# Query weights read once, and the projection and the expert gathers in one block

### What does this kernel compute?

```python
h = h + jnp.concatenate([ya, yb, yc], axis=-1) @ w_out[i]
h = h + peer(rmsnorm(h, g_ffn[i]), w_q[i], sub_keys[i], expert_u[i], expert_v[i])
...
q = (nf @ w_q).reshape(t, PEER_HEADS, D_KEY)
q1, q2 = q[..., : D_KEY // 2], q[..., D_KEY // 2:]
s1 = jnp.einsum("thd,hkd->thk", q1, sub_keys[:, 0])
s2 = jnp.einsum("thd,hkd->thk", q2, sub_keys[:, 1])
v1, i1 = lax.top_k(s1, TOPK)
v2, i2 = lax.top_k(s2, TOPK)
cand = (v1[..., :, None] + v2[..., None, :]).reshape(t, PEER_HEADS, TOPK * TOPK)
vals, ci = lax.top_k(cand, TOPK)
...
ug = expert_u[ib]
act = jax.nn.gelu(jnp.einsum("td,tkd->tk", xb, ug)) * gb
vg = expert_v[ib]
return jnp.einsum("tk,tkd->td", act, vg)
```

### What was edited?

The projection, which was a loop, is cut into parts (product, turn, square, add, scale, out) that the engines call one by one, and its block and that of the gathers become one; the mixer's own instructions move into functions with nothing else altered. `w_q` is loaded once: half heads 0 to 7 are computed for tile 0 ahead of the loop (two of them in the midst of the projection, with the search of the first head), and for tiles 1 to 3 and then half heads 8 to 15 for all four tiles (512 columns) among the first pairs, one step every three halves of a pair. One head instead of two is searched ahead of the loop. The first gathers wait for the projection's weights in their places. Token rows of tile 0 are copied by ScalarE on the chip; those of the others are loaded once and copied to the second half by ScalarE.

```diff
-        chunks += 2 * [cols(t["w_q"][0], c) for c in (0, 512, 1024, 1536)]
-        C_IN, C_OUT, C_Q, C_Q2 = 0, 5, 7, 11
+        chunks += [cols(t["w_q"][0], c) for c in (0, 512, 1024, 1536)]
+        C_IN, C_OUT, C_Q = 0, 5, 7
         place = [(3, 0)[(i - C_Q) % 2] if i >= C_Q else i % 4 for i in range(len(chunks))]
         nth = [place[0:i + 1].count(place[i]) for i in range(len(chunks))]
...
+                self.pe = steps("pe", [x for p, t in (((0, 0), None), ((0, 1), None), ((1, 0), 0), ((1, 1), None), ((2, 0), 1), ((2, 1), None),
+                                                      ((3, 0), 2), ((3, 1), 3))
+                                       for x in [("p",) + p] + ([] if t is None else [("t", t, 0), ("t", t, 1)])])
+                dvl = [("add", 0, 0), ("add", 0, 1), ("rstd", 0), ("scale", 0), ("add", 1, 0), ("out", 0, 0), ("out", 0, 1), ("add", 1, 1)]
+                dvl += [("rstd", 1), ("scale", 1), ("add", 2, 0), ("out", 1, 0), ("out", 1, 1), ("add", 2, 1), ("rstd", 2), ("scale", 2)]
+                dvl += [("add", 3, 0), ("out", 2, 0), ("out", 2, 1), ("add", 3, 1), ("rstd", 3), ("scale", 3), ("out", 3, 0), ("out", 3, 1)]
+                self.dv = steps("dve", dvl)
...
+            def product(self, eng, i, n):
+                if i == 0:
+                    wait_chunk(eng, self.c0 + n)
+                if i == 3:
+                    eng.wait_ge(dve_done, self.dv["out", 1, 1])
+                for k in range(KD):
+                    mm = nc.tensor.matmul(bank[:, self.sums[i][n], :], self.src[:, k, i * P:(i + 1) * P],
+                                          chunk_view(self.c0 + n)[:, k, :], start=k == 0, stop=k == KD - 1)
+                mm.then_inc(pe_done, 1)
+
+            def turn(self, eng, i):
+                eng.wait_ge(dve_done, self.dv["scale", i])
                 for n in range(2):
...
+                    for k in range(4):
+                        kk = 4 * n + k
+                        mm = nc.tensor.transpose(bank[:, self.turns[i][n], k * P:(k + 1) * P], self.rows[:, i, kk * P:(kk + 1) * P], ident)
+                    mm.then_inc(pe_done, 1)
+
...
-        later = region(0, 3 * HH * NK).rearrange("p (t g k) -> p t g k", t=3, g=HH)
-        first = region(6144, HH * NK).rearrange("p (g k) -> p g k", g=HH)
-        qT = [region(10240 + i * 3 * P, 3 * P) for i in range(2)]
+        scores = region(0, NT * HH * NK).rearrange("p (t g k) -> p t g k", t=NT, g=HH)
+        qT = [region(10240 + i * S, S) for i in range(2)]
+        AHEAD = HH // 2
+        STEPS_Q = [(g, 0, 1) for g in range(AHEAD)] + [(g, 1, NT) for g in range(AHEAD)] + [(g, 0, NT) for g in range(AHEAD, HH)]
+        N_Q = len(STEPS_Q)
+
+        def scored_by(tt, g):
+            return 1 + next(i for i, (g_, t0, t1) in enumerate(STEPS_Q) if g_ == g and t0 <= tt < t1)
+
+        def row_of(tt):
+            return (tt + NT - 1) % NT
         o = 11264
         kv = region(o, 2 * TOPK).rearrange("p (two k) -> p two k", two=2)
...
-        START = [("head", 0, 0), ("head", 0, 1), ("gates", 0, 0, 2)]
+        START = [("head", 0, 0), ("gates", 0, 0, 1)]
         REST = []
         for tt in range(NT):
-            batches_of = [((0, 2), (2, 4), (4, 6), (6, 8)), ((0, 2), (2, 4), (4, 8)), ((0, 4), (4, 8)), ((0, 4), (4, 8))][tt]
+            batches_of = [((0, 1), (1, 2), (2, 4), (4, 6), (6, 8)), ((0, 2), (2, 4), (4, 8)), ((0, 4), (4, 8)), ((0, 4), (4, 8))][tt]
...
-            return min(ALL_STEPS, -(-ALL_STEPS * n // (HEAD_EVERY * N_HEADS)))
+            return min(ALL_STEPS, -(-ALL_STEPS * n // (HEAD_EVERY * (N_HEADS - 1))))
...
-        EARLY, LATE, TURN = (0, 1, 2, 3, 4, 5), (6, 7, 8, 2, 3, 4, 0, 1), 98
+        EARLY, LATE, TURN = (4, 0, 1, 2, 3, 5), (6, 7, 8, 1, 2, 3, 4, 0), 98
...
-        def q_at(g):
-            return 2 + 5 * g // 2
         q_pairs = {}
-        for g in range(HH):
-            for pair, what in ((q_at(g), "q0"), (q_at(g) + 1, "q1"), (q_at(g) + 2, "copy_q"), (q_at(g) + 3, "s"), (q_at(g) + 4, "copy_s")):
-                q_pairs.setdefault(pair, []).append((what, g))
+        for i in range(AHEAD, N_Q):
+            for j, what in enumerate(("q", "copy_q", "s", "copy_s")):
+                q_pairs.setdefault(1 + 3 * (i - AHEAD) // 2 + j, []).append((what, i))
...
-        def load_twice(sp, tt):
+        def load_once(sp, tt):
             for g in range(2):
-                for lo in range(2):
-                    sp.dma_start(twice[tt % 2][lo * HALF:(lo + 1) * HALF, g, :],
-                                 xn_dram[tt * P + g * HALF:tt * P + (g + 1) * HALF, :]).then_inc(rows_twice[tt % 2], 16)
+                sp.dma_start(twice[tt % 2][0:HALF, g, :], xn_dram[tt * P + g * HALF:tt * P + (g + 1) * HALF, :])\
+                  .then_inc(rows_once[tt % 2], 16)
+
+        def copy_first_rows(g, lo):
+            nc.scalar.activation(twice[0][lo * HALF:(lo + 1) * HALF, g, :], rows[g * HALF:(g + 1) * HALF, 0, :], ACT.Copy)\
+              .then_inc(rows_twice, 1)
+
+        def copy_twice(eng, tt):
+            eng.wait_ge(rows_once[tt % 2], 32 * ((tt + 1) // 2))
+            nc.scalar.activation(twice[tt % 2][HALF:P, :, :], twice[tt % 2][0:HALF, :, :], ACT.Copy).then_inc(rows_twice, 1)
...
-                    sp.wait_ge(q_done, 2 * HH)
+                    sp.wait_ge(q_done, N_Q)
...
-                sp.dma_start(xn_dram.rearrange("(t p) d -> p t d", p=P), rows[:, :, :]).then_inc(rows_out, 16)
-                sp.wait_ge(rows_out, 16)
-                load_twice(sp, 0)
-                for c, groups in ((C_Q + 2, 4), (C_Q + 3, 8), (C_Q2, 12), (C_Q2 + 1, 16), (C_Q2 + 2, 20), (C_Q2 + 3, 24)):
+                mixer_sync(sp)
+                sp.wait_ge(dve_done, projection.dv["scale", NT - 1])
+                sp.dma_start(xn_dram[P:S, :].rearrange("(t p) d -> p t d", p=P), rows[:, 1:NT, :]).then_inc(rows_out, 16)
+                for c, groups in ((C_Q + 2, AHEAD + 4), (C_Q + 3, 2 * AHEAD)):
                     sp.wait_ge(q_done, groups)
                     load_chunk(sp, c)
+                sp.wait_ge(rows_out, 16)
                 sp.wait_ge(row_added, second_use + 1)
-                load_twice(sp, 1)
+                load_once(sp, 1)
                 mid_sp(sp)
...
+                        elif place_of[n] in (0, 1):
+                            eng.wait_ge(pe_done, projection.pe["p", 3, 0])
+                        elif place_of[n] in (2, 3, 5):
+                            eng.wait_ge(pe_done, projection.pe["p", 3, 1])
                         elif place_of[n] in (6, 7):
-                            eng.wait_ge(q_done, 2 * HH)
+                            eng.wait_ge(q_done, N_Q)
...
+                mixer_vector(eng)
                 nc.vector.tensor_tensor(ident2, ident[:, 0:HALF], ident[:, HALF:P], ALU.add).then_inc(ident2_ok, 1)
-                for _ in search(START):
+                opening = search(START)
+                eng.wait_ge(row_in, projection.row_at)
+                projection.add(eng, 0, 0)
+                projection.add(eng, 0, 1)
+                projection.scale(eng, 0)
+                projection.add(eng, 1, 0)
+                projection.out(eng, 0)
+                projection.add(eng, 1, 1)
+                projection.scale(eng, 1)
+                for _ in range(length(START[0])):
+                    next(opening)
+                projection.add(eng, 2, 0)
+                projection.out(eng, 1)
+                projection.add(eng, 2, 1)
+                projection.scale(eng, 2)
+                projection.add(eng, 3, 0)
+                projection.out(eng, 2)
+                projection.add(eng, 3, 1)
+                projection.scale(eng, 3)
+                for _ in opening:
                     pass
+                projection.out(eng, 3)
                 ahead = search(REST)
                 between = Aside(chain(kv_dve(eng), mid_vector(eng, 0)))
                 for tt in range(NT):
-                    eng.wait_ge(rows_twice[tt % 2], 64 * (tt // 2 + 1))
+                    eng.wait_ge(rows_twice, tt + 4)
...
+                mixer_scalar(eng)
+                projection.square(eng, 0)
+                projection.square(eng, 1)
+                for i in range(2):
+                    copy_q(i)
+                for i in range(2):
+                    copy_s(i)
+                exponentials(batches[0])
+                projection.square(eng, 2)
+                projection.square(eng, 3)
+                for g in range(2, AHEAD + 1):
+                    if g < AHEAD:
+                        copy_q(g)
+                    if g > 2:
+                        copy_s(g - 1)
+                    if g == 2:
+                        eng.wait_ge(pe_done, projection.pe["p", 3, 1])
+                    if g < 6:
+                        copy_first_rows((g - 2) // 2, g % 2)
...
+                    if pair % (GK // PAIR) == GK // PAIR - 8 and tt + 1 < NT:
+                        copy_twice(eng, tt + 1)
...
-                def queries(i, g, ks, lo, width):
```

(238 more changed lines are left out.)

320 lines of the change are left out of this document (92 added, 228 removed).

### Where does the old version spend its time?

The page is one execution under the profiler, slowest core; times in us unless marked ns, Lnnn a source line. Parts: engine busy times, 40 slices in busy tenths (PEclk is TensorE's granted clock), DMA queues, the critical chain, the costliest instruction groups (busy, mean ns, idle before and its releaser), DMA issues. The chain is left out here.

```text
span 3159.1 us, 33335 instructions
## 1 busy us (share of the span) xinstructions
PE 2549.0 (81%) x12787; PEld 1192.6 (38%) x12787; DVE 1382.4 (44%) x3088; ACT 690.8 (22%) x1946; POOL 713.5 (23%) x632
## 2 busy tenths in 40 slices
PE   8997885675556858766788987869999999899994
PEld 4454332341111414322345766733333333333331
DVE  3945666667778686566544143151111111111113
ACT  1212322322223232353223152110101000000001
POOL 0202343334444434544431010200000000000002
PEclk9998997897777989778999998979999999999997
DMA  5229999999999999999996472189999999999996
GB/s 191 104 72 368 400 377 370 389 400 421 420 416 415 416 401 411 381 407 415 421 421 265 140 233 70 54 347 414 410 414 404 415 413 411 405 420 411 406 414 261
DMA packets 152577, 1099.44 MB, mean 348 GB/s; under 512 B 17792, under 2 KB 24448, under 8 KB 54656
## 3 DMA queue, kind: packets, MB, share of 16 engines
q0 software_dynamic: 79232, 556.31, 43.6%
q1 hardware_dynamic: 64896, 529.97, 42.2%
q10 hardware_dynamic: 8288, 11.02, 1.0%
HBM read 1065.77 MB, written 31.46 MB: 347 GB/s over the span
## 5 line engine op out<-in xcount | busy, mean ns | idle before, releaser
L1996 PE MATMUL banks<-arena,spare 128*64 128x512 f32 x2048 | 645.5, 765 | 429.3 <-ACT spare L1937 422.1
L1867 DVE SCALAR_TENSOR_TENSOR arena<-arena 128x1024 f32<-128x1024 f32 x512 | 626.3, 1227 | 443.0 <-DMA arena<-in_expert_uv,picked 442.0
L1758 POOL DMA_INDIRECT arena<-in_expert_uv,picked x512 | 584.4, 1141 | 921.5 <-PE banks L1996 713.5
L2249 PE MATMUL banks<-arena,aT 128*64 128x512 f32 (+1 forms) x4032 | 613.5, 504 | 26.2 <-DMA arena<-in_expert_w 25.5
L1996 PEld LDWEIGHTS banks<-arena,spare 128*64 128x64 f32 x2048 | 149.3, 162 | 840.9 <-ACT spare L1937 599.3
L2249 PEld LDWEIGHTS banks<-arena,aT 128*64 128x64 f32 (+1 forms) x4032 | 213.7, 125 | 400.4 <-issue 356.9
L2573 DVE TENSOR_SCALAR aT<-banks 128x512 f32<-128x512 f32 (+1 forms) x49 | 30.2, 616 | 627.0 <-PE banks L2267 627.0
L2261 PE MATMUL banks<-arena,aT 128*64 128x512 f32 (+1 forms) x2016 | 303.9, 501 | 0.4
L2189 POOL DMA_INDIRECT picked<-moe_rows,extra x32 | 30.5, 954 | 1016.8 <-PE banks L2235 933.7
L1926 ACT ACTIVATE spare<-spare 128x2 f32<-128x2 f32 x256 | 52.0, 203 | 901.0 <-DVE arena L1867 900.9
L1154 PE MATMUL banks<-aT,arena 128*128 128x256 f32 x768 | 181.5, 395 | 1.7 <-DVE aT L1119 1.7
(11 more groups left out here) (316 smaller groups left out, 2099.7 us busy)
## 6 DMA issues: line engine op xcount, KB each, us to landing
arena<-in_expert_w SPq DMA_DIRECT2D x192, 2048.0 KB, 36.3
arena<-in_mid_w SPq DMA_DIRECT2D x58, 1024.0 KB, 9.0
arena<-in_w_q SPq DMA_DIRECT2D x8, 2048.0 KB, 13.2
expert_rows<-aT ACTq DMA_DIRECT2D x70, 128.0 KB, 9.0
arena<-in_expert_uv,picked POOLq DMA_INDIRECT x512, 12.4
expert_rows<-h SPq DMA_DIRECT2D x8, 1024.0 KB, 14.8
arena<-in_w_in SPq DMA_DIRECT2D x3, 2048.0 KB, 13.8
arena<-in_w_out SPq DMA_DIRECT2D x2, 2048.0 KB, 7.8
```

The lines of the kernel that those rows point to most:

```text
L1758: eng.indirect_dma_start(places[place_of[n]], None, uv_rows, bass.IndirectOffsetOnAxis(ap=eidx[:, n:n + 1], axis=0))\
L1867: nc.vector.scalar_tensor_tensor(out=u, in0=u, scalar=1.0, in1=twice[tt % 2][:, n % 2, :], op0=ALU.mult, op1=ALU.mult, accum_out=dots[:, k ...
L1996: mm = nc.tensor.matmul(bank[g * HALF:(g + 1) * HALF, sum_bank[tt] + half, :], diag[:, (n + g) % NDIAG, :], places[place_of[n + g]][:, D + ...
L2249: mm = nc.tensor.matmul(bank[tile, b_, 0:width], xT[:, c % 2 * 4 + k, r0:r0 + nrows], w[:, k * D + lo:k * D + lo + width], start=c % 2 == ...
```

### How long did it take before?

| | |
|---|---|
| median of 3 runs | 3154.69 us (3153.26 to 3154.82) |
| profiled execution, its own time | 3160.97 us |
| its span | 3159.1 us |
| mean granted TensorE clock | 0.902 |
| TensorE busy | 2549.0 us, 81% of the span |
| VectorE busy | 1382.4 us, 44% |
| mean DMA rate | 348 GB/s |
| gathers | 512, 12.4 us from issue to landing |

### What did the forecast say?

Transfers bound the kernel where the change acts, then TensorE in the packed stretch. First sum 32 us earlier, about 30 given back, some 10 saved later: gathers end about 8 us earlier, giving 3147 us, range 3122 to 3165.

### What happened to the run time?

The edit hardly moved the run time (-0.24%).

| | before | after |
|---|---|---|
| median of 19 runs | 3154.69 us | 3147.78 us |
| span of the profiled execution | 3159.1 us | 3146.2 us |
| mean granted TensorE clock | 0.902 | 0.905 |

The ratio after to before is 0.9976, with a 95% interval of 0.9969 to 0.9982: about 7 us less. The medians stand 6.9 us apart and the two profiled executions 12.9 us, so a place in one trace is good to some 6 us against the other.

The account below looks back on a forecast made before the run.

Parts of the forecast that it names:

- The first sum comes 32 us earlier: Before the sums: first sum near 233 us, not 265.4, as only eight 128-column steps at 1.95 us stand ahead.
- The packed steps make TensorE the limit and give back about 30 us: Sixteen wide query steps in the first 26 pairs idle the DMA queues, giving back about 30 us of the earlier start.
- The first 26 pairs take 185 us, perhaps 175, so that pair 26 comes at 418 us: Packed stretch: queries 104 us, sums 61, scores some 20, so 185 or perhaps 175; pair 26 near 418 instead of 410.
- Behind pair 26 some 16 us are won, 10 of them by smaller row loads and earlier mid weights: After pair 26 (near 418, not 410 us): no query work; smaller, earlier loads save some 10; gathers end about 8 earlier.
- Four weight chunks less are 21 us of transfers: Transfers: four repeated weight chunks of 2.1 MB removed, about 21 us at 398 GB/s.
- A packed stretch 10% longer ends at 3162 us: Slower case: packed stretch 10% above its 185 us, gathers behind it short of data places, end at 3162 us.

### Why the small gain was forecast, and which steps missed

The main cause of the measured 7 us: the weighted sums of the gathers begin 35 us earlier (at 230 us instead of 265), because half of the query steps were taken from ahead of the loop, and waits with them; and of these 35 us about 30 are lost again in the next 178 us, where the other query steps are packed so densely that TensorE sets the pace and the DMA queues fall to a share of 0.74 (from 320 to 420 us). With the loop held back by repeated matmuls, so that the first sum came 31 us later, the kernel took 30 us more. With half of each packed query product left out it took 20 us less, and the DMA share in the stretch rose to 0.91.

- *The first sum comes 32 us earlier.* Right as a number: 35 us. But the terms that were named, eight query steps of 1.95 us less and a wait of 5.64 us, make 21 us, and the other 11 had no term. In the traces TensorE computed queries for 21 us less ahead of the first sum, and was idle for 13 us less. The search of a second head, which left the same place, is not shown to have had a share: before, ScalarE came to the first sum straight from copying the last scores.
- *The packed steps make TensorE the limit and give back about 30 us.* Right in kind, and in size by the traces: the lead fell from 35 us at the first sum to 5 at pair 26 (gathers 51 and 52). Between 300 and 400 us TensorE computed queries for 59 us instead of 38, and the DMA share fell from 1.00 to 0.76. The forecast did not fit itself here: 32 us earlier at the start and 8 us later at pair 26 would be 40 us given back; 30 goes with the lower of its two lengths, 175 us.
- *The first 26 pairs take 185 us, perhaps 175, so that pair 26 comes at 418 us.* Mis-sized: they took 178 us, up to 408 us, and pair 26 came earlier than before (413) and not later. The work of TensorE, forecast as 185 us, was 171: 100 us of query steps instead of 104, 54 of sums instead of 61, 16 of scores instead of 20. Another 11 us were idle time, 7.5 of them one wait, for which the forecast had no term. The price of the sums was a mean, 2.34 us for a pair, from a stretch at a granted clock of 0.91; in the packed stretch, at 0.96, the mean was 2.09 us.
- *Behind pair 26 some 16 us are won, 10 of them by smaller row loads and earlier mid weights.* Not borne out as a size: from pair 26 (5 us ahead) to the last gather (15 us) the two traces gain 10 us, and by the medians the whole is only 7. That no query work is left there won nothing at first: at pair 44, behind the last query step of the kernel before, the lead was 1 to 3 us. The first load of mid weights was issued 10 us earlier (539 us instead of 549). No run took the rows or the mid weights alone, so their share stays open. The errors of this term and of the stretch cancel: pair 26 came 13 us better against the kernel before than forecast, and what followed came out worse. That the sum was so close is luck.
- *Four weight chunks less are 21 us of transfers.* True as a duration, but not as a gain. Read again in the changed kernel (and written to unused DRAM), the same bytes cost about 4 us, at the edge of what the runs can tell. Left out of the old kernel alone, in a variant that computes other queries, they were worth 9 us, as much as the whole change. In the old kernel part of them ran while all places for gathers were full and no sum had begun, and in the new one most of them fit into the idle time that the packing makes.
- *A packed stretch 10% longer ends at 3162 us.* Not tested; by the forecast's own numbers, 10% of 185 us on top of 3147 make 3165.
- *Not seen: a new wait.* With one head searched ahead instead of two, the gates of the third head, made in one batch with the fourth, came too late for gather 32. ScalarE waited 5.7 us for them and TensorE 7.5 us for ScalarE. With the batch split in two the kernel took 6 us less than the changed one. So this small order of work is nearly as large as the whole measured gain.

The Trainium skill, Perfetto Trace Analysis, section Optimization Strategy, says that a kernel with several regimes may gain from interleaving them. The trace agrees for the start: the first gather now goes out at 194 us, within the projection, where before the DMA share was 0.00 between 160 and 200 us. The trace also shows the limit of it here: of 40 us by which the first gather moved forward, 7 us are left at the end.

The transfers behind the stretch run at up to 421 GB/s over 100 us (800 to 900 us) in both kernels. The Trainium skill, HBM Reference, section Specifications (TRN2), gives about 425 GB/s for a core that streams alone, and the trace agrees.

### What carries over to other kernels?

Before work is moved beside a transfer-bound loop, sum it for each iteration on the engine that does it: here 1.94 us of sums plus two thirds of a query step and of its scores, 6.2 to 7.5 us per pair, passed the 5.3 us that a pair's transfers take (2.1 MB at 398 GB/s), and most of the early start was eaten. Try the smallest part of a change alone: here leaving out the second weight reads gave as much as the whole. Saved bytes counted here only where a transfer could have gone in their place; where all buffers were full, or another engine set the pace, they bought idle time. When less is prepared ahead of a loop, check for each result in what batch it is made and which iteration needs it first.

### What was not expected of the hardware?

Two stretches in which TensorE was 95 and 86% busy (230 to 320 and 320 to 420 us) ran at a granted clock of 0.96 and 0.94, while the next one, at 54% busy, was granted 0.70; the transfers were at a share of 0.97 in the slow one all the same. The price of the sums followed the clock: the first 26 pairs took TensorE 54.3 us, where they took 62.4 in the kernel before at 0.90, 13% more cheaply. Most pairs took 1.94 us in both kernels; dearer ones stood behind longer waits, like the pair at gather 32 in the changed kernel, with 3.68 us behind 7.45 us of idle time, and pair 26 in the one before, with 3.59 behind 2.63. The windows of these two, the changed kernel first (busy time of TensorE, its weight loads, VectorE, ScalarE and GpSimd, then granted clock, DMA share and GB/s):

```profile
338.91:342.59 3.68, 3.68 (x9) 0.84 (x9) 1.44 (x3) 1.48 (x6) 0.00 (x0) 0.50 0.01 2
```

```profile
409.02:412.61 3.59, 3.58 (x9) 0.76 (x9) 2.69 (x7) 0.00 (x0) 0.00 (x0) 0.52 1.02 424
```

Their granted clock, 0.50 and 0.52, is the lower of TensorE's two levels, 1.2 GHz of 2.4. A query step of 384 columns was no cheaper in the packed stretch: 5.43 us, against two halves of 2.75 to 2.85 before.
